# Retention V and gate half products: weight sums made by VectorE in place instead of by accumulating DMA, with three operands moved

**Profile.** One profiled execution on the slowest core, in us unless ns is written; L12 is line 12 of the kernel. 1 busy time (PEld: TensorE's weight loads), 2 busy tenths in 40 slices (PEclk: granted clock), 3 DMA queues, 4 the chain that ended last, 5 costly groups with the idle time before them and its releaser, 6 DMA issues.

```text
span 1427.0 us, 19412 instructions
## 1 busy us (share of the span) xinstructions
PE 1395.6 (98%) x7532; PEld 1174.9 (82%) x7532; DVE 927.3 (65%) x1466; ACT 709.1 (50%) x1276; POOL 362.8 (25%) x197
## 2 busy tenths in 40 slices
PE   9999899999999999999998999999999999999998
PEld 7987787747889888888887988888988988888886
DVE  4886556555234887778628335698747578888735
ACT  5225445355244755544445277754735664445442
POOL 5331122063453000000144144457536000000032
PEclk9999999999999999999999999999999999999999
DMA  5637886820326322333232142221113433323131
GB/s 210 209 81 216 214 189 160 286 93 1 120 82 214 116 94 71 104 118 118 89 121 91 58 148 89 77 73 61 56 64 118 148 118 118 119 89 116 62 133 59
DMA packets 75452, 167.85 MB, mean 118 GB/s; under 512 B 4577, under 2 KB 4961, under 8 KB 73697
## 3 DMA queue, kind: packets, MB, share of 16 engines
q1 hardware_dynamic: 66368, 144.78, 30.0%
q0 software_dynamic: 6528, 12.58, 5.4%
q10 hardware_dynamic: 2464, 9.25, 1.7%
HBM read 156.10 MB, written 10.50 MB: 117 GB/s over the span
## 4 chain that ended last, share of the span: by engine, by line
PE 83%; DMA 4%; DVE 4%; ACT 3%; POOL 3%; issue 1%; DVEq 0%; ACTq 0%; SPq 0%; POOLq 0%
PE bank L661 25%; PE bank L662 25%; PE bank L663 25%; DMA vg<-in_ret_w_in_dram 1%; POOL w_lo L509 1%; PE bank L1067 1%; PE bank L1023 1%; DMA v_tm<-v_kept 1%; POOL side_lo L509 1%; PE bank L714 1%; DVE w_lo L2304 1%; DMA w_raw<-in_ret_w_out_dram 1%; PE bank L894 1%; DMA w_raw<-in_ret_w_in_dram 1%; PE bank L798 1%
## 5 line engine op out<-in xcount | busy, mean ns | idle before, releaser
L509 POOL TENSOR_TENSOR w_lo<-w_raw,w_hi 128x1024 fp32r<-128x1024 f32 (+1 forms) x92 | 216.3, 2374 | 808.9 <-ACT w_hi L1749 565.0
L661 PE MATMUL bank<-act_hi,w_hi 128*128 128x512 f32 (+1 forms) x816 | 294.0, 360 | 1.0 <-DVE act_lo L2189 0.6
L663 PE MATMUL bank<-act_hi,w_lo 128*128 128x512 f32 (+1 forms) x816 | 292.7, 359 | 0.0
L662 PE MATMUL bank<-act_lo,w_hi 128*128 128x512 f32 (+1 forms) x816 | 292.6, 359 | 0.0
L661 PEld LDWEIGHTS bank<-act_hi,w_hi 128*128 128x128 f32 x816 | 154.8, 190 | 24.4 <-DVE act_lo L2189 1.1
L663 PEld LDWEIGHTS bank<-act_hi,w_lo 128*128 128x128 f32 x816 | 154.8, 190 | 22.5
L662 PEld LDWEIGHTS bank<-act_lo,w_hi 128*128 128x128 f32 x816 | 154.9, 190 | 22.0
L2488 DVE TENSOR_TENSOR t_lo<-quarter,t_hi 128x1024 fp32r<-128x1024 f32 x84 | 106.9, 1272 | 39.6 <-ACT t_hi L1723 39.2
L1723 ACT ACTIVATE t_hi<-quarter 128x1024 fp32r<-128x1024 f32 x84 | 88.7, 1056 | 87.2 <-PE bank L663 86.3
L661 PE MATMUL bank<-t_hi,fast_hi 128*128 128x512 f32 x336 | 130.7, 389 | 0.0
L662 PE MATMUL bank<-t_lo,fast_hi 128*128 128x512 f32 x336 | 130.7, 389 | 0.0
(11 more groups left out here) (329 smaller groups left out, 2961.2 us busy)
## 6 DMA issues: line engine op xcount, KB each, us to landing
w_raw<-in_mlp_w_up_dram SPq DMA_DIRECT2D x32, 1024.0 KB, 5.4
quarter<-in_mlp_w_down_dram SPq DMA_DIRECT2D x48, 512.0 KB, 6.4
w_raw<-in_gdn_w_in_dram SPq DMA_DIRECT2D x16, 1024.0 KB, 5.6
w_raw<-in_ret_w_in_dram SPq DMA_DIRECT2D x14, 1024.0 KB, 8.3
vg<-in_ret_w_in_dram SPq DMA_DIRECT2D x8, 1024.0 KB, 7.1
vg<-in_ret_w_in_dram POOLq DMA_DIRECT2D x16, 512.0 KB, 9.2
w_raw<-in_ret_w_out_dram SPq DMA_DIRECT2D x8, 1024.0 KB, 5.0
w_raw<-in_mlp_w_down_dram SPq DMA_DIRECT2D x8, 1024.0 KB, 4.9
```

The source lines that it names most:

```text
L509: done = nc.gpsimd.tensor_tensor(LO[slot][:, kt, :], RAW[raw][:, kt, :], HI[slot][:, kt, :].bitcast(F32), ALU.subtract)
L661: pe.matmul(dst, sta_hi, mov_hi, start=first, stop=False, skip_group_check=adds)
L662: pe.matmul(dst, sta_hi, mov_lo, start=False, stop=False, skip_group_check=adds)
L663: return pe.matmul(dst, sta_lo, mov_hi, start=False, stop=last, skip_group_check=adds)
```

**Starting point.**

| | before |
|---|---|
| median of 3 runs | 1429.97 us (1429.13 to 1430.86) |
| profiled execution | 1429.12 us, its span 1427.0 us |
| granted clock, mean | 0.994 |
| PE / PEld busy | 1395.6 us (98%) / 1174.9 us (82%) |
| DVE (VectorE) busy | 927.3 us (65%) |
| ACT (ScalarE) busy | 709.1 us (50%) |
| POOL (GpSimd) busy | 362.8 us (25%) |
| accumulating DMA queue (q0) | 6528 packets, 12.58 MB |

**Reference program.**

```python
def retention(h, w_in, gn_gain, w_out):
    proj = (h @ w_in).astype(jnp.float32)          # 1024 -> 6144
    q, k, v, g = jnp.split(proj, [1024, 2048, 4096], axis=-1)
    q, k = rotary(q), rotary(k) * RET_QK_DIM ** -0.5
    ...                                            # 4 heads, chunked scan, out = intra + q_dec @ S
    o = ((o - mu) * lax.rsqrt(var + EPS)).reshape(b, T, RET_V_W) * gn_gain
    y = jax.nn.silu(g) * o
    return y.astype(h.dtype) @ w_out               # 2048 -> 1024
```

**Change tried.** VectorE makes all four sums, halves of 128x1024 at a time: TMP = B11+B12, then B11 = TMP+B22 in place, TMP = B11+B21 in place once product 3 has been read, and B12 = B12+B22 in place. The accumulating DMAs and GpSimd's part go. Since VectorE now reads B11 and B21 later, the next unit's B11 and B21 are asked for after the fourth sum. The activation sum N4 is made earlier and lies where Q tiles 4 to 7 were, so Q, not K, is written to HBM and brought back, and B22 of unit 0 is loaded before the stage begins. The first two chunks of w_out are loaded in the stage, ahead of the residual and V that come back.

```diff
-    n4_raw = big("n4_raw", [P, CK, 2 * P], F32, 92)
+    n4_raw = big("n4_raw", [P, CK, 2 * P], F32, 56)
...
-               for which, at in ((S1, resid_at), (S2, resid_at + 8 * KB), (N4, big_at + 24 * KB))}
+               for which, at in ((S1, resid_at), (S2, resid_at + 8 * KB), (N4, big_at + 8 * KB))}
...
+        def vg_raw(u, p):
+            return vg[u][(B11, B21, B11, TMP, B12, B22, TMP)[p]]
...
# SyncE, stream_vg
+                def after_sums(u):
+                    sp.wait_ge(sem("t_summed"), 8 * (u + 1))
+                    quarter_in(u + 1, B11)
+                    quarter_in(u + 1, B21)
+
+                def out_chunk(c):
+                    if c < 2:
+                        sp.wait_ge(sem("t_summed"), 8 * VG)
+                    else:
+                        sp.wait_ge(w_ready, 2 * (RET_OUT[1] + c - 1))
...
+                sp.wait_ge(sem("roped"), 4)
+                sp.dma_start(q_kept, qk_t[:, 4:KT, :]).then_inc(sem("kept"), 16)
                 sp.wait_ge(w_ready, 14)
                 quarter_in(0, B11)
                 sp.wait_ge(w_ready, 16)
                 quarter_in(0, B21)
-                after(0, 1, B21, 1)
-                sp.wait_ge(sem("roped"), KT)
-                sp.dma_start(k_kept, qk_t[:, KT + 4:2 * KT, :]).then_inc(sem("kept"), 16)
-                after(0, 3, B11, 1)
-                sp.wait_ge(sem("hid_low"), 4)
-                quarter_in(0, B22)
+                after_sums(0)
                 after(0, 4, B12, 1)
                 after(0, 5, B22, 1)
-                after(1, 1, B21, 2)
...
-                after(1, 3, B11, 2)
+                after_sums(1)
...
-                after(2, 1, B21, 3)
-                after(2, 3, B11, 3)
+                after_sums(2)
                 after(2, 4, B12, 3)
                 after(2, 5, B22, 3)
+                out_chunk(0)
+                out_chunk(1)
...
# GpSimd
-            third_sum(0)
             low_parts(4, RET_OUT[1])
-            for u in range(VG):
-                pool.wait_ge(sem("t_summed"), 2 * u + 2)
-                pool.wait_ge(sem("t_ready"), 2 * 7 * u + 2)
-                pool.wait_ge(sem("vg_added"), 96 * u + 32)
-                add_quarter(u, B11, B12)
-                pool.wait_ge(sem("t_ready"), 2 * (7 * u + 2) + 2)
-                pool.wait_ge(sem("vg_added"), 96 * u + 64)
-                add_quarter(u, TMP, B21)
-                if u + 1 < VG:
-                    third_sum(u + 1)
...
# ScalarE
                 if i == 3:
+                    act.wait_ge(sem("kept"), 16)
+                    sum_high(N4)
                     quarter_high(0, 0)
...
                 quarter_high(u, 3)
-                if u == 0:
-                    act.wait_ge(sem("kept"), 16)
-                    sum_high(N4)
...
# VectorE
+            def sum_of(u, n, to, a, b):
+                for half in range(2):
+                    kt = slice(2 * half, 2 * half + 2)
+                    dve.tensor_tensor(vg[u][to][:, kt, :], vg[u][a][:, kt, :], vg[u][b][:, kt, :], ALU.add)\
+                        .then_inc(sem("t_summed"), 1)
+            def first_sum(u):
...
+                sum_of(u, 0, TMP, B11, B12)
+            def second_sum(u):
+                dve.wait_ge(sem("quarter_landed3"), 16 * (u + 1))
+                dve.wait_ge(sem("t_ready"), 2 * 7 * u + 2)
+                dve.wait_ge(sem("t_summed"), 8 * u + 2)
+                sum_of(u, 1, B11, TMP, B22)
+            def fourth_sum(u):
+                dve.wait_ge(sem("quarter_landed1"), 16 * (u + 1))
+                dve.wait_ge(sem("t_ready"), 2 * (7 * u + 3) + 2)
+                dve.wait_ge(sem("t_summed"), 8 * u + 4)
+                sum_of(u, 3, TMP, B11, B21)
+            def third_sum(u):
+                dve.wait_ge(sem("t_summed"), 8 * u + 4)
+                sum_of(u, 2, B12, B12, B22)
...
             quarter_low(0, 1)
             for u in range(VG):
-                if u == 2:
-                    second_sum(2)
+                first_sum(u)
+                second_sum(u)
                 quarter_low(u, 2)
...
                 quarter_low(u, 3)
+                third_sum(u)
+                quarter_low(u, 4)
                 product_add(u, 1)
+                fourth_sum(u)
+                quarter_low(u, 5)
                 if u == 0:
-                    sum_low(N4)
-                quarter_low(u, 4)
-                quarter_low(u, 5)
+                    roped(7)
...
                 if u + 1 < VG:
-                    if u != 1:
-                        second_sum(u + 1)
                     quarter_low(u + 1, 0)
```

More of the change, by code:

```diff
@@ L130, in hybrid_trunk @@
     s3_raw = big("s3_raw", [P, CK, 2 * P], F32, 76)
-    n4_raw = big("n4_raw", [P, CK, 2 * P], F32, 92)
+    n4_raw = big("n4_raw", [P, CK, 2 * P], F32, 56)
     vg = [{B11: w_raw[:, 0, :, :], B21: w_raw[:, 1, :, :]} for u in range(4)]
-    for u, (at12, at22, at_sum) in enumerate(((80, 88, 48), (80, 88, 64), (32, 40, 48), (32, 40, 48))):
+    for u, (at12, at22, at_sum) in enumerate(((80, 88, 48), (80, 88, 64), (32, 40, 80), (32, 40, 48))):
         for which, at in ((B12, at12), (B22, at22), (TMP, at_sum)):
@@ L144, in hybrid_trunk @@
               nc.dram_tensor("v_kept1", (P, 2, D), F32, kind="Internal").ap()]
-    k_kept = nc.dram_tensor("k_kept", (P, CK, T), F32, kind="Internal").ap()
+    q_kept = nc.dram_tensor("q_kept", (P, CK, T), F32, kind="Internal").ap()
     rope_tmp = big("rope_tmp", [P, 4, T], F32, 64)
@@ L295, in vg_bank @@
             return (0 if u % 2 == 0 else 6) if PRODUCTS[p][0] == "x" else (4 if p == 1 else 2)
-        def vg_rows(which, half):
-            k = CK * (which in (B21, B22)) + 2 * half
-            return slice(k, k + 2)
+        def vg_raw(u, p):
+            return vg[u][(B11, B21, B11, TMP, B12, B22, TMP)[p]]
         def vg_cols(u, which):
@@ L362, in after @@
                     quarter_in(v, which)
+                def after_sums(u):
[7 more added lines that the diff above has]
+                        sp.wait_ge(w_ready, 2 * (RET_OUT[1] + c - 1))
+                    rows = ret_w_out[0].rearrange("(k p) n -> p k n", p=P)
+                    sp.dma_start(w_raw[:, c % 2, :, :], rows[:, c % 4 * CK:(c % 4 + 1) * CK, c // 4 * GC:(c // 4 + 1) * GC])\
+                        .then_inc(w_landed[c % 2], 16)
+                sp.wait_ge(sem("roped"), 4)
+                sp.dma_start(q_kept, qk_t[:, 4:KT, :]).then_inc(sem("kept"), 16)
                 sp.wait_ge(w_ready, 14)
@@ L397, in stream_vg @@
                 sp.wait_ge(sem("vg_back"), 16)
-                sp.dma_start(qk_t[:, KT + 4:2 * KT, :], k_kept).then_inc(sem("vg_back"), 16)
+                sp.dma_start(qk_t[:, 4:KT, :], q_kept).then_inc(sem("vg_back"), 16)
                 sp.wait_ge(t_ready, 2 * (7 * 3 + 6) + 2)
@@ L402, in stream_vg @@
                 sp.dma_start(v_tm[:, 1, 0:2, :], v_kept[1]).then_inc(sem("vg_back"), 16)
+                for c in range(2, 8):
+                    out_chunk(c)
             def stream(start, groups, w, chunks, col0=0):
@@ L429, in stream @@
                     quarter_in(0, B12)
+                    quarter_in(0, B22)
                 with sp.Fori(0 if c0 else 2, groups) as g:
@@ L452, in quarters @@
                     for n, (half, side, freed, count) in enumerate((
-                            (0, 0, sem("t_ready"), VG_T + 7 * (unit - 1) + 4), (1, 0, sem("t_summed"), 2 * VG + 4 * unit),
+                            (0, 0, sem("t_ready"), VG_T + 7 * (unit - 1) + 4), (1, 0, sem("t_summed"), 8 * VG + 4 * unit),
                             (0, 1, sem("t_ready"), VG_T + 7 * (unit - 1) + 5),
@@ L482, in _ @@
             stream_vg()
-            stream(RET_OUT, 2, ret_w_out[0], 4)
             sp.dma_start(ba_raw[:, :, :], gdn_w_in[0].rearrange("(k p) n -> p k n", p=P)[:, :, 4 * D:GDN_IN])\
@@ L551, in _ @@
                 low_side(j, HEAD_SLOTS[0][j])
[L552 to L563, removed]
-            third_sum(0)
-            low_parts(4, RET_OUT[1])
-            for u in range(VG):
-                pool.wait_ge(sem("t_summed"), 2 * u + 2)
-                pool.wait_ge(sem("t_ready"), 2 * 7 * u + 2)
-                pool.wait_ge(sem("vg_added"), 96 * u + 32)
-                add_quarter(u, B11, B12)
-                pool.wait_ge(sem("t_ready"), 2 * (7 * u + 2) + 2)
-                pool.wait_ge(sem("vg_added"), 96 * u + 64)
-                add_quarter(u, TMP, B21)
-                if u + 1 < VG:
-                    third_sum(u + 1)
+            low_parts(4, RET_OUT[1])
             low_parts(RET_OUT[1], RET_OUT[1] + 2)
@@ L769, in half_products @@
                     if u == 0 and which in (S2, S1, S3, N4):
-                        pe.wait_ge(sem("hid_low"), {S2: 2, S1: 2, S3: 3, N4: 4}[which])
+                        pe.wait_ge(sem("hid_low"), {S2: 2, S1: 2, N4: 3, S3: 4}[which])
                     for half in range(2):
@@ L1549, in quarter_high @@
                 q, which = 7 * u + p, PRODUCTS[p][2]
-                if p in (3, 4, 6):
```

(48 more changed lines are left out.)

**Outcome.** Change in run time: -1.4%.

The changed kernel takes 1410.50 us (median of 4 runs, 1410.09 to 1410.83), the kernel before beside it 1430.27 us (1429.13 to 1430.86); the ratio is 0.9856, 95% interval 0.9842 to 0.9869. The forecast was 1419 us with a range of 1415 to 1427 us: the direction was right, the size was not.

The account below looks back on a forecast made before the run. TensorE was taken to bound the V and gate stage, 37.7 us a unit against VectorE's 36.4 us at most. Waits of 9.7 + 2.4 us plus about 2 us, less 3 us, gave 11 us gained: 1419 us, range 1415 to 1427 us.

Parts of the forecast that it names:

- TensorE paces the stage: V and gate projections: TensorE sets the pace, busy 35.4 to 45.1 us in stretches of 37.5 to 48.5 us.
- the four waits for low parts: V and gate projections: TensorE's four waits for a low part, 9.0 us together, counted as gained.
- 0.7 us wait for a drained tile: V and gate projections: one TensorE wait for a drained tile, 0.7 us, counted as gained.
- the price of the half-rate matmuls: After the waits at 152 and 234 us: matmuls at 0.43 instead of 0.23 us, about 2 us to gain.
- 3 us taken off for new short waits: Deduction from the 14 us sum for new short waits, 3 us, leaving 11 us gained.
- walk through a unit: New order in a V and gate unit: each low half is ready 1 to 3 us before its product.
- VectorE's load was bounded at 36.4 us in a unit: Low halves, sum halves, product additions and gate gains: 36.4 us at most, beside TensorE's 37.7 us.
- the attention: After the stage: TensorE's 2.4 us wait for a centred tile; early output weights should remove most of it.
- The feared side, late B11 and B21: Loads landing in 12 and 18 us stall TensorE 4 to 5 us at each of three handovers; about 1434 us.

**Why the prediction was right in direction and 9 us short.**

**The main cause.** The accumulating loads landed 8.4 us after their issue in the median and up to 13.6 us, with three pairs in line per unit, and VectorE or ScalarE stood still for them (14.1 us of VectorE's time alone), with TensorE waiting behind. With the change VectorE makes each weight sum in 2.4 us and waits for no transfer in the stage. The time that TensorE loses in the V and gate stage (all distances between starts of neighbouring matmuls, less the usual 0.2265 us) fell from 14.8 to 0.85 us. With everything of the change but VectorE's sums, on the kernel before, the time was 1421.3 us, against 1410.1 us with them, and from the first projection matmul to the first scores 255.2 against 245.3 us: about 10 us are theirs in the stage. The order alone, with the sum for the next unit behind its first low parts, gained only 2.8 us, because the wait moved from the first product of unit 1 (4.5 us) to its fourth (5.96 us). And the same kind of traffic put back for nothing into the changed kernel, 7.3 MB in the stage in one kernel and 9.4 MB in another against 10.5 MB before, left the stage at 245.2 us: it is the waiting in line, not the bytes.

**Right: TensorE paces the stage, and the four waits for low parts go.** All of them, 9.0 us, went as forecast. The forecast also counted a 0.7 us wait for a drained tile as gone, 9.7 us in all; that one stayed, at 0.6 us. With the restart behind each wait, the gaps removed are 10.0 us (10.8 to 0.85).

**Wrong: the price of the half-rate matmuls.** The slow matmuls behind the two long waits were put at about 2 us. At 152 us eleven steps took 4.75 us instead of 2.49, at 234 us eleven took 4.21 instead of 2.49: 4.0 us. The granted clock had dropped to its lower level, 1.2 of 2.4 GHz, after waits of 4.5 and 3.2 us; the matmul steps are 0.43 us there and 0.23 us at full clock. The Trainium skill, page "TensorE: Matmul & The Clock Gate", section "What's actually happening", says that the gate's default state is the throttled one and activity releases it. By that rule the clock cost hangs on the waits and goes with them, and the trace agrees: the stage's mean clock rose from 0.97 to 1.00.

**Wrong: 3 us taken off for new short waits.** There were none. The forecast's own walk through a unit had put every low part 1 to 3 us ahead of its product, and no product was late for its split; the deduction had no row behind it. VectorE's load was bounded at 36.4 us in a unit; a stretch of 37.5 us shows 31.45 us.

**Right, a little small: the attention.** The forecast had 2.4 us for the early output weights, one wait of TensorE behind what it took for 8 us of GpSimd's splits (they took 9.3 us). From the first scores to the first output matmul it took 57.8 us before and 54.3 us after, 3.5 us less. With the weights late again in the changed kernel both waits of TensorE were back (2.2 and 0.5 us) and it took 57.3 us: 3.0 of the 3.5 us are the early weights'.

**Not foreseen, and not shown to be the change's: 1.0 us of clock far behind it.** A wait of 2.6 us at the end of the first MLP is there in both kernels, and in these two traces the clock fell after it only before. It also fell there in the changed kernel with the output weights late, and in the changed kernel with 7.3 MB of idle adds in the stage, but not in the kernel before with the order alone changed. So it does not go with VectorE's sums, and no run shows it to be the change's gain; in the measured difference it is luck. The stretch around that wait, before, then after:

```profile
780.00:785.00 5.00, 4.82 (x27) 4.53 (x28) 4.63 (x11) 1.70 (x5) 5.00 (x2) 0.66 0.25 45
```

```profile
763.00:768.00 5.00, 4.45 (x36) 4.25 (x37) 4.57 (x11) 1.65 (x5) 5.00 (x2) 1.00 0.25 48
```

The sum, in spans: 10.0 of gaps, 4.0 of half rate, 3.5 at the attention, 1.0 of clock later, less 0.5 for a slower start of the program, is 18.0 of the 18.2 us between the two profiled spans. The two profiled executions differ by 18.6 us in time and the medians by 19.8 us, since the profiled execution of before was its fastest.

**Which step failed.** Two terms of the forecast's sum: 3 us taken off for waits that did not come (measured 0), and about 2 us for half-rate matmuls that cost 4.0 us. With these two as measured, the same sum gives 1414 us, still 3.4 us above the time. Those are the attention (1.1 us), the clock in the first MLP (1.0 us), the gaps (0.3 us) and the difference between spans and medians (1.6 us), less the slower start (0.5 us).

**The feared side, late B11 and B21, did not come.** Asked for only after the fourth sum, these loads landed in 6.1 us (median), and even at 9.5 us, with idle accumulating loads put back beside them, no wait of TensorE came of it.

**What ties the adds into a line.** Each add goes into a tile that a load, a sum or a reader must have left first, and GpSimd waits for that: the add of B22 into unit 1's B12 was issued at 136.9 us, 19.2 us after GpSimd had nothing else to do, when that B12 had landed. The Trainium skill, page "DMA: Bandwidth & Descriptors", section "Rules for kernel authors", says that an accumulating transfer reads its destination and writes it later with nothing holding the bytes between, so that earlier writes have to be waited for by their semaphore; the trace has that wait here: GpSimd stood idle for those 19.2 us until the plain load had landed.

**What to carry to other kernels.**

A sum by an accumulating DMA takes none of VectorE's time, but here it was a link of 6 to 15 us in a chain; with three such links in a 38 us unit, both orders tried left a wait. If the engine that splits the operands has room (VectorE had 97 us of work in a 162 us stage), let it make the sum. Where an in-order engine waits for a transfer, look at what stands ready behind it, and before moving the waiting instruction, look at what is issued only when it is done: the wait may just move. When a wait is going to vanish, count the slow matmuls behind it one by one, and take nothing off the sum that no row supports.

**What the runs showed of the hardware that was not expected.**

- The DMA engines' busy share nearly doubled at no cost in the stage: with 0.71 instead of 0.38 the plain 1 MB loads of B12 and B22 took 15.8 us instead of 10.4 us (median), and those of B11 and B21 9.5 instead of 6.1 us, and the stage still took 245.2 us.
- The clock after a wait of 2.6 us differs between traces of kernels that do the same around it (0.66 or 0.67 against 1.00 over 5 us), even between the changed kernel with idle adds in the stage and without. What decides it was not tried.
